# Moving 32 modulation row pieces from the scan stage to the feature stage of an eight-core mixer block

### Which function is being tuned?

```python
def modulation(cvec, w_ada, b_ada):
    m = jnp.matmul(jax.nn.silu(cvec), w_ada) + b_ada
    return jnp.split(m[..., None, :], N_MOD, axis=-1)
...
sh1, sc1, g1, sh2, sc2, g2 = modulation(c, ada_w[l], ada_b[l])
zl = jnp.matmul(xl * (1.0 + sc1) + sh1, w_in[l])
ya_l = chunk_gmlp(zl[..., :A_WIDTH], zl[..., A_WIDTH:b0], gm_ws[l], gm_bs[l])
yb_l, yb_c = rwkv_mixer(zl[..., b0:c0], zc[..., b0:c0], ...)
yc_l, yc_c = na_mixer(zl[..., c0:], zc[..., c0:], na_rpb[l], ctx_out)
mix_l = jnp.matmul(jnp.concatenate([ya_l, yb_l, yc_l], axis=-1), w_out[l])
xl = layer_norm(ALPHA * xl + g1 * mix_l, ln1_g[l], ln1_b[l])
xl = layer_norm(ALPHA * xl + g2 * sq_relu_mlp(xl * (1.0 + sc2) + sh2, w_up[l], w_down[l]),
                ln2_g[l], ln2_b[l])
```

### What was edited?

The 32 row pieces move into the feature stage: 20 into the products that precede its first pair, and four into each of feature pairs 0, 1 and 2. They get two slots of their own. The ring of 14 slots then holds only `w_out`, `w_up` and `w_down` pieces: four are issued in each of scan pairs 2, 3 and 4, right behind the wait for the last solve in pair 2, and the last two in pair 5. The banks, and the places where ScalarE copies and VectorE adds, follow. The helper parts of a bias now share one buffer (`lwb_high` goes).

```diff
-ROWS_WHOLE, RINGW = 2 * KT, 8
-ROW_AFTER, ROWS_TURNED_AFTER = (6, 9, 12, 14), 17
-ROW_AFTER_FIRST = (14, 15, 16, 17)
+ROWS_WHOLE, RINGW = 2 * KT, 2
+ROWS_LORA = 20
+ROWS_PAIRS = 3
+ROW_AT = (6, 8, 10, 12)
+ROWS_TURNED_AT = 14
...
-RING2, ROWS_FROM, FREED_EARLY, FREED_LATE = 14, 3, 4, 3
+RING2, FREED_EARLY, FREED_LATE = 14, 4, 3
-FIRST_SLOTS = (0, 11, 12, 13, *range(1, 11), RING2)
+FIRST_SLOTS = (0, *range(3, RING2), 1, 2, RING2)
+UNSHARED = RING2 - 2
...
+def row_yield(i):
+
+    return 4 + 3 * (i // 2) + i % 2
...
@@ SyncE
+            for i in range(RINGW):
+                whole_row(sp, i)
             sp.wait_ge(A["done"], 1)
...
-            for n in range(FIRST_LORA + RING1, FIRST_LORA + 12):
-                piece(n)
+            row = RINGW
+            for n in range(8):
+                while row < RINGW + ROWS_LORA and row_yield(row - RINGW) < 4 * n + 4:
+                    whole_row(sp, row)
+                    row += 1
+                piece(FIRST_LORA + RING1 + n)
+            for i in range(row, RINGW + ROWS_LORA):
+                whole_row(sp, i)
             for j in range(BPAIRS):
-                for n in range(FIRST_LORA + 12 + 4 * j, min(FIRST_LORA + 16 + 4 * j, N1)):
-                    piece(n)
+                for x in range(4):
+                    n, i = FIRST_LORA + 12 + 4 * j + x, RINGW + ROWS_LORA + 4 * j + x
+                    if n < N1:
+                        piece(n)
+                    if j < ROWS_PAIRS and i < ROWS_WHOLE:
+                        whole_row(sp, i)
                 if j + 1 == BPAIRS:
...
-                    for i in range(8):
-                        whole_row(sp, i)
...
                 if j + 3 == BPAIRS:
+                    sp.wait_ge(R["rows"], ROWS_WHOLE)
                     load_vectors(0)
...
                 if 1 < j < last:
-                    for i in range(8 * j - 8, 8 * j):
-                        whole_row(sp, i)
                     load_vectors(j + 1)
                     load_keys(j + 1)
                     if j == 2:
...
                         scatter(last)
                         features_stored(sp)
-                    for n in ((), (), (0,), (1, 2), (3,))[j]:
+                        there(sp, ("mt", ROWS_WHOLE // 4 - 1))
+                    for n in range(4 * j - 8, 4 * j - 4):
                         piece2(n)
                 elif j == last:
...
-                    sp.wait_ge(R["rows"], ROWS_WHOLE)
-                    for n in range(4, RING2):
+                    for n in range(UNSHARED, RING2):
                         piece2(n)
...
@@ TensorE, feature stage
-            finish(tiles((LORA, LORA + 1)))
-            finish(tiles((BTILE, BTILE + 1)))
+            first_features = (s for pair in ((LORA, LORA + 1), (BTILE, BTILE + 1)) for s in tiles(pair))
+            i = 0
+            for y, _ in enumerate(first_features, 1):
+                if i < ROWS_LORA and row_yield(i) == y:
+                    row_piece(i)
+                    i += 1
+                elif i and i % 4 == 0 and row_yield(i - 1) == y - 1:
+                    quarter_turned(i // 4 - 1)
...
+                    if j < ROWS_PAIRS and y in ROW_AT:
+                        row_piece(ROWS_LORA + 4 * j + ROW_AT.index(y))
+                    if j < ROWS_PAIRS and y == ROWS_TURNED_AT:
+                        quarter_turned(ROWS_LORA // 4 + j)
                 lower_blocks(j, 0, 3)
                 upper_blocks(j)
...
@@ TensorE, scan stage
-                    if rows is not None and n in places:
-                        row_piece(rows + places.index(n))
-                    if rows is not None and j > 1 and n == ROWS_TURNED_AFTER:
-                        quarter_turned(rows // 4)
...
-                        for i in ((), (4, 5), (6, 7))[g] if j == 1 else ((4,), (5,), (6, 7))[g]:
-                            row_piece(rows + i)
...
-                if rows is not None:
-                    quarter_turned(rows // 4 + 1)
```

More of the change, by code:

```diff
@@ L221, in bank_uses, with rows @@
         tile(n)
+    rows_before = ROWS_LORA // 4
+    def rows(n, summing, turning):
+        add(("mr", n), summing, "s")
+        add(("mt", n), turning, "v")
+    for n in range(rows_before):
+        rows(n, 4 + n % 2, 6 + n % 2)
     rotating = cycle(range(6))
@@ L231, in bank_uses @@
         add(("bg", j), 7, "v")
+        if j < ROWS_PAIRS:
+            rows(rows_before + j, 5, 7)
         for g in range(3):
@@ L238, in chain @@
         add(("ch", j, kind, n), 6, "v")
-    def rows(n):
-        add(("mr", n), 7, "s")
-        add(("mt", n), 7, "v")
     for j in range(BPAIRS):
+        if j == 1:
+            rotating = cycle((0, 1, 2, 3, 4, 5, 7))
         if j + 1 == BPAIRS:
@@ L252, in bank_uses @@
                 chain(j - 1, *CHAIN[n - CHAIN_FROM])
-        if 1 <= j <= ROWS_WHOLE // 8:
-            rows(2 * j - 2)
         for g in range(3):
@@ L263, in bank_uses @@
                 add(("mean", j - 1), 6, "v")
-        if 1 <= j <= ROWS_WHOLE // 8:
-            rows(2 * j - 1)
         for g in range(3):
@@ L422, in build_block @@
         lwb_parts, ind_r = f0(2 * P, F32R), f0(NI, F32R)
-        lws, lwb, lwb_high = f0(3 * P), f0(2 * P), f0(2 * P, F32R)
+        lws, lwb = f0(3 * P), f0(2 * P)
         restart = f0(3 * T)
@@ L434, in build_block @@
         sgd = cR_s[:, 6 * T:]
+        row_turning = f0(512)
+        whole_rows = [f0(PIECE2) for _ in range(RINGW)]
         phase.close()
@@ L460, in build_block @@
         masks = fc(2 * P)
-        row_turning = fc(512)
+        rectified_even = fc(512)
         inclusive, eye, pairs = masks[:, 0:P], masks[:, P:P + T], masks[:, P:]
@@ L464, in build_block @@
         raw2 = [ring2[:, PIECE2 * b:PIECE2 * b + PIECE2] for b in range(RING2)]
-        rring2 = raw2[ROWS_FROM:ROWS_FROM + RINGW]
         aside = fc(2 * IW + TOK + NI * BASE)
@@ L478, in build_block @@
         H = f2(KT * T).rearrange("p (b i h t) -> p b i h t", b=2, i=4, h=2)
-        rectified_s, hid = (row_turning, aside[:, PIECE2:PIECE2 + 512]), (aside[:, PIECE2 + 512:PIECE2 + 1024], f2(512))
+        rectified_s, hid = (rectified_even, aside[:, PIECE2:PIECE2 + 512]), (aside[:, PIECE2 + 512:PIECE2 + 1024], f2(512))
         raw2 += [f2(PIECE2) for _ in range(FREED_EARLY - 1 + FREED_LATE)]
@@ L510, in build_block @@
         E = {n: sem("second_" + n) for n in ("columns", "x", "steps", "summed", "local", "var", "std", "normed", "h", "final", "stored")}
+        whole_rows_loaded = [sem(f"whole_modulation_rows_{b}_loaded") for b in range(RINGW)]
         rawld2 = [sem(f"raw2_slot_{b}_loaded") for b in range(SLOTS2)]
@@ L565, in wait_piece2 @@
         def wait_piece2(eng, n):
-            rows = ROWS_WHOLE // RINGW if ROWS_FROM <= slot2(n) < ROWS_FROM + RINGW else 0
-            eng.wait_ge(rawld2[slot2(n)], 16 * (rows + turn2(n)) + 16)
+            eng.wait_ge(rawld2[slot2(n)], 16 * turn2(n) + 16)
         def length(n):
@@ L643, in whole_row @@
                 eng.wait_ge(R["rows"], i - RINGW + 1)
-            eng.dma_start(rring2[i % RINGW], adaquarters[i]).then_inc(rawld2[ROWS_FROM + i % RINGW], 16)
+            else:
+                there(eng, ("rg", 1))
+                ready(eng, ("pv", CPAIRS - 1))
+            eng.dma_start(whole_rows[i % RINGW], adaquarters[i]).then_inc(whole_rows_loaded[i % RINGW], 16)
         @block.sync
@@ L1100, in _, with row_piece, quarter_turned @@
             mm.then_inc(full(("mix",)), 1)
-            finish(tiles((LORA, LORA + 1)))
-            finish(tiles((BTILE, BTILE + 1)))
+            def row_piece(i):
+                pe.wait_ge(whole_rows_loaded[i % RINGW], 16 * (i // RINGW) + 16)
+                key, part = ("mr", i // 4), i % 4
+                bank = fill(key) if part == 0 else banks[USES[key][0]]
+                for u in range(4):
+                    mm = pe.matmul(bank[32 * u:32 * u + 32, :], csil32[:, 4 * part + u, :], whole_rows[i % RINGW][:, 512 * u:512 * u + 512],
+                                   start=part == 0, stop=part == 3)
+                mm.then_inc(R["rows"], 1)
+            def quarter_turned(n):
+                key = ("mt", n)
+                ready(pe, ("mr", n))
+                bank = fill(key)
+                for x in range(4):
+                    mm = pe.matmul(bank[:, 2 * x:2 * x + 2], row_turning[:, P * x:P * x + P], partial_sum, start=True, stop=True)
+                mm.then_inc(full(key), 1)
+            first_features = (s for pair in ((LORA, LORA + 1), (BTILE, BTILE + 1)) for s in tiles(pair))
[6 more added lines that the diff above has]
+                    quarter_turned(i // 4 - 1)
             def rates(name, j, src, at):
@@ L1170, in keys_turned @@
                 mm.then_inc(full(key), 1)
[L1172 to L1188, removed]
             def first_product(j, name, g):
@@ L1238, in _ @@
                 pe.wait_ge(F["bias"], j + 1)
[L1239 to L1250, removed]
+                for y, _ in enumerate(nxt, 1):
+                    if y == 1:
```

(74 more changed lines are left out.)

### What did one profiled run look like?

How to read it: one execution, slowest core, us unless ns; L and a number is a source line. 1 busy time by engine, 2 the same in 40 slices (tenths; PEclk the granted TensorE clock), 3 DMA queues, 4 the chain that set the end, 5 groups by cost and what they waited for, 6 DMA issues and landing times.

```text
span 1477.3 us, 25416 instructions; the slowest of 8 cores (1453.7 to 1477.3 us)
## 1 busy us (share of the span) xinstructions
PE 1235.0 (84%) x10946; PEld 849.5 (58%) x10946; DVE 591.4 (40%) x1042; ACT 291.8 (20%) x540; POOL 364.7 (25%) x436
## 2 busy tenths in 40 slices
PE   3677699999978999999997798789977987776765
PEld 0245489999758988887886676667542332221211
DVE  0222277765356446877689533443332000000002
ACT  0112201111350142243325133133110000000000
POOL 1000053343005202968758558000000000000000
PEclk9978989999998999999998889899987999999998
DMA  9998699876673214432624878889999999999996
GB/s 285 321 310 271 224 274 272 256 208 193 205 220 99 66 44 139 131 114 71 198 104 141 259 208 284 246 287 293 332 337 342 340 336 343 339 340 342 334 343 230
DMA packets 103814, 357.51 MB, mean 242 GB/s; under 512 B 42680, under 2 KB 46288, under 8 KB 75544
## 3 DMA queue, kind: packets, MB, share of 16 engines
q1 hardware_dynamic: 87528, 296.95, 62.0%
q10 hardware_dynamic: 16176, 58.95, 12.9%
HBM read 333.80 MB, written 22.05 MB: 241 GB/s over the span
## 4 chain that ended last, share of the span: by engine, by line
PE 39%; DMA 32%; POOL 15%; SPq 7%; DVE 3%; issue 3%; ACT 1%; ACTq 0%; POOLq 0%; DVEq 0%
DMA buf<-w_up 9%; DMA buf<-w_down 9%; POOL buf L888 7%; PE bank L1306 7%; PE bank L916 7%; POOL buf L887 7%; PE bank L917 7%; PE bank L918 7%; DMA buf<-ada 7%; DMA buf<-diagonal_blocks 2%; SPq L736 2%; DMA turned_inverse_blocks<-buf 2%; PE bank L1023 1%; SPq L733 1%; PE bank L1144 1%
## 5 line engine op out<-in xcount | busy, mean ns | idle before, releaser
L1306 PE MATMUL bank<-buf 128*64 128x512 f32 x1152 | 278.0, 612 | 86.7 <-DMA buf<-w_down 43.9
L916 PE MATMUL bank<-buf 128*128 128x330 f32 (+1 forms) x832 | 296.1, 356 | 10.5 <-POOL buf L867 4.6
L917 PE MATMUL bank<-buf 128*128 128x330 f32 (+1 forms) x832 | 289.5, 348 | 0.0
L918 PE MATMUL bank<-buf 128*128 128x330 f32 (+1 forms) x832 | 289.3, 348 | 0.0
L1306 PEld LDWEIGHTS bank<-buf 128*64 128x64 f32 x1152 | 76.9, 139 | 263.3 <-issue 110.0
L916 PEld LDWEIGHTS bank<-buf 128*128 128x128 f32 x832 | 160.8, 193 | 33.3 <-issue 11.5
L918 PEld LDWEIGHTS bank<-buf 128*128 128x128 f32 x832 | 160.5, 193 | 9.1
L917 PEld LDWEIGHTS bank<-buf 128*128 128x128 f32 x832 | 161.0, 193 | 7.6
L865 POOL CAST buf<-buf 128x1024 fp32r<-128x1024 f32 x30 | 34.9, 1163 | 375.3 <-DMA buf<-wst 375.3
L888 POOL TENSOR_TENSOR buf<-buf 68x30 f32<-68x30 f32 (+9 forms) x180 | 118.9, 660 | 14.1
L887 POOL TENSOR_TENSOR buf<-buf 68x30 f32<-68x30 f32 (+9 forms) x180 | 116.2, 645 | 14.1
(11 more groups left out here) (247 smaller groups left out, 1360.2 us busy)
## 6 DMA issues: line engine op xcount, KB each, us to landing
buf<-w_up SPq DMA_DIRECT2D x64, 1024.0 KB, 32.6
buf<-w_down SPq DMA_DIRECT2D x64, 1024.0 KB, 32.9
buf<-ada SPq DMA_DIRECT2D x32, 1024.0 KB, 10.5
buf<-adaquarters SPq DMA_DIRECT2D x32, 1024.0 KB, 18.0
buf<-adarows ACTq DMA_DIRECT2D x60, 512.0 KB, 6.7
buf<-wst SPq DMA_DIRECT2D x52, 512.0 KB, 5.6
buf<-w_out SPq DMA_DIRECT2D x16, 1024.0 KB, 24.1
buf<-wvu SPq DMA_DIRECT2D x16, 512.0 KB, 6.8
```

The source lines that it names most:

```text
L916: pe.matmul(dst, wh[slot][:, c], high, start=k == 0, stop=False)
L917: pe.matmul(dst, wh[slot][:, c], rest, start=False, stop=False)
L918: mm = pe.matmul(dst, wl[slot][:, c], high, start=False, stop=k == KT - 1)
L1306: mm = pe.matmul(dst[hs, :], lhs, piece[:, columns(b, h)], start=first, stop=last_one)
```

### How long did it take before?

| what | value |
|---|---|
| time, median of 3 runs | 1486.21 us (1479.73 to 1490.47) |
| span of the profiled execution, slowest core | 1477.3 us |
| TensorE busy | 1235.0 us (84%) |
| VectorE, ScalarE, GpSimd busy | 591.4, 291.8, 364.7 us |
| chain that ended last | PE 39%, DMA 32%, POOL 15%, SPq 7% |
| bytes moved | 357.51 MB, mean 242 GB/s |
| row pieces' matmuls (L1178), first and last start | 849.0 and 1021.0 us |
| TensorE's waits for row pieces (adaquarters) | 12.3 us, 4 times |

### Faster or slower?

Change in run time: +2.0%.

The kernel after the change takes 1515.64 us (median of 4 runs, 1507.34 to 1520.07) against 1486.78 us before: the ratio is 1.0195, with a 95% interval of 1.0154 to 1.0237. It is slower by about 29 us, where 12 us faster had been forecast.

The account below looks back on a forecast made before the run. Bounds: the full TensorE in the feature stage, releasing GpSimd's solves, and the full DMA at the end. Pair 5 near 1037 and a continuous stream gave 1041 + 130 x 3.18 + 11 = 1465; predicted 1474 us, between 1453 and 1497.

Parts of the forecast that it names:

- TensorE's room and the bound at the end: Feature stage and kernel end: TensorE is full at 40.00 of 40.00 us, and the DMA is full at 330 GB/s.
- 30 us ahead of the first solve, and the last solve later by the same: Feature stage: 24 row pieces and six turnings cost 30 us, so GpSimd's solves end near 955 instead of 924 us.
- Scan pair 4 begins 45 to 50 us after the last solve, and takes 12 us less without its rows: Scan: pair 4 starts near 1003 us, sheds 9 us of pieces and 3 us of waits from 47; pair 5 near 1037.
- Ten pieces loaded early save 32 us at the end: Weight stream: 14 pieces loaded by pair 5 instead of four, continuous from about 1041 us; 32 us gained, 20 paid back.
- The other side that was named: Feature stage: two slots make TensorE wait or pieces cost 1.6 us, solves slip 55 us, near 1503; slower by over 1% 0.18.

### Why was the prediction wrong?

The main cause: the row pieces' products were almost free where they stood, and are not where they went. With nearly all their products taken out, the kernel before became only 5 us faster (1482.1 against 1487.4 us), and the kernel after 25 us faster (1490.75 against 1515.64 us). In the feature stage TensorE is full (busy for 40.00 of 40.00 us from 520 to 560 us), and the pieces, their turnings and some waits put the scan's first product off by 54.2 us in the median of the cores (772.9 to 827.1). The scan and the end gave back only 23 of these, and 30.8 us remain at the end.

What had been forecast was 1474 us: 30 us lost ahead of GpSimd's six solves, 20 us of them still left when the stream of weights becomes continuous in the last scan pair, and 32 us saved at the end by ten weight pieces loaded early. For the slowest core of the profile this meant the last scan pair at 1037 us and the end at 1465 us; they came at 1071.7 and 1516.7 us. So 35 us of the miss arose ahead of the last pair and 17 us behind it.

- *TensorE's room and the bound at the end.* Right: TensorE is full in the feature stage before and after, a row piece takes 1.07 us there (34.09 us for 32), and the last 300 us follow the weight stream at 330 GB/s.
- *30 us ahead of the first solve, and the last solve later by the same.* Mis-sized, and by the wrong path. The first solve starts 41.1 us later (24 pieces of 1.07 us make 26, six turnings of 0.8 to 0.95 us make 5, and 2 us were late already; the 8 us left are put down to small idle times ahead of the pieces, of which the traces show 8.6 to 10.0 us for all 32, with no releaser). And the last solve does not follow the first. On the slowest cores GpSimd had caught up part of the loss by the end of solve 4 (35 us late, from 47 us at the start of solve 1), then waited 34.94 us for its next blocks instead of 14.54, because SyncE issues in a fixed order, and the stores of solve 4 stand behind a load that waits for scan pair 0, which waits for the end of the feature stage. So all 32 pieces counted and not 24. Two experiments show it: eight pieces cut to almost nothing behind the first solve's release saved as much (9 us, 1506.5 us) as eight ahead of it (8 us, 1507.9 us), and took the wait ahead of solve 5 from 32.6 to 14.4 us in the median of the cores; and letting SyncE issue solve 4's stores first cut the idle time to 19.68 us and the kernel to 1507.0 us. The last solve came 47.7 us later, not 31.
- *Scan pair 4 begins 45 to 50 us after the last solve, and takes 12 us less without its rows.* The first held (49.1 us on the slowest core); the second was mis-sized. Pair 4 took 44.1 us on the slowest core (47.7 before), not 35. With the weight ring filled as late as before it took 39.7 us in the median of the cores, against 44.1 after the change and 48.6 before it, and began 38.7 us after the last solve instead of 48.1. So the four ring pieces that now stand ahead of each pair's own blocks took back about half of what pair 4 gained, and the kernel without them was 12 us faster than the change as made (1503.5 us).
- *Ten pieces loaded early save 32 us at the end.* This is the step that failed outright. From the end of the scan to the end of the kernel it took 390.2 us before and 388.2 us after, medians of the cores. The forecast had the stream of weights continuous from about 1041 us on. Instead the DMA idles around the end of the scan (a share of 0.44 from 1040 to 1060 us, 0.54 to 1080, 0.55 from 1120 to 1140, 0.71 from 1160 to 1180; some 43 us of a full DMA are missing from 1040 to 1180) where before it was at 0.98 to 1.00, so the lead of 32 us is lost again. The ring has 14 slots and seven more that open in and right behind the last pair, and SyncE waits 70.7 us there for TensorE's products to free slots: once the early pieces fill the ring, a further piece must wait for a slot. It also waits some 40 us there for other products, copies and sums; how much of the gaps belongs to either is not shown. With the early filling undone this stretch took 390.3 us (1099.3 to 1489.6), no longer than before.
- *The other side that was named*, two slots too few for the transfers, did not occur: on the slowest core TensorE waits for no transfer of a row piece, on the others for 0.3 to 2.1 us. With the products of 29 pieces cut to almost nothing it waits 7.9 to 14.2 us, so the two slots are just enough for whole pieces.

The shift of 30.8 us is thus made of 47.7 us at the last solve, less 12.6 us in scan pairs 3 and 4 up to pair 5's first products, 2.3 us in pair 5 and 2.0 us in the tail. What stays open is what the pieces' transfers cost in the scan, and so how much of the 12.6 us would be kept by a kernel that moves the transfers and not the products; that was not tried.

### What carries over to other kernels?

Before work is moved from a stage with gaps to one without, take its products out where they are and look at the end: what is free in the gaps costs its whole length elsewhere. A queue that issues in a fixed order joins two chains that look independent, so ask of each delayed engine which waits stand ahead of the next issue, not only which engine releases it. And loading ahead into a ring gained nothing here (390.2 us from the end of the scan to the end before, 388.2 after), since it then stood full; look at what would be short when the stream begins. The loads in front of the scan's own small loads were a cost (1515.6 against 1503.5 us).

### What did the runs show of the hardware?

While the row pieces' products stood in the scan, TensorE's granted clock there was higher. The kernel before, one core, 920 to 1030 us, all engines (PE, PEld, DVE, ACT, POOL busy, PEclk, DMA share, GB/s), and the row pieces' line alone in the same stretch (PE, PEld, PEclk, DMA share, GB/s):

```profile
920.00:1030.00 110.00, 94.27 (x1930) 72.58 (x1922) 45.05 (x121) 30.92 (x70) 3.72 (x7) 0.91 0.85 266
```

```profile
920.00:1030.00 110.00, 19.29 (x136) 2.90 (x128) 0.91 0.85 266
```

The kernel before with the products of 31 of the 32 row pieces cut to 8 columns, one core, the same two views:

```profile
920.00:1030.00 110.00, 87.91 (x1748) 80.54 (x1750) 42.78 (x115) 30.84 (x69) 4.15 (x9) 0.77 0.84 268
```

```profile
920.00:1030.00 110.00, 3.46 (x32) 2.18 (x32) 0.77 0.84 268
```

Some 16 us of row products are gone, but TensorE is busy for only 6 us less, and the granted clock is lower: 0.75 to 0.83 on the eight cores, against 0.87 to 0.95 with whole pieces. Between the two levels, 1.2 and 2.4 GHz, the granted clock spent more time at the lower one once the gaps between the scan's small products were no longer filled. In the kernel after, without row pieces in the scan, it is 0.77 to 0.81 in this stretch, and 0.81 to 0.86 with the ring filled as before, so the row pieces are not all that it depends on. The page "TensorE: Matmul & The Clock Gate" of the Trainium skill, section "HAM oscillation — how this bites in real kernels", describes an engine that pauses between groups of products and falls back to the lower clock; the trace agrees as far as means can show it (0.91 against 0.77 on the two cores above). That products in the gaps can pay back a part of their own time in this way, some 10 of 16 us of TensorE's busy time here, was not expected.
